# A transformer layer on eight cores: new opening, extra matmuls around the feed-forward's front, key weights in pairs, late modulation two steps later

**Profiler page.** One profiled execution on the slowest core, in us unless ns is written; L12 is line 12 of the kernel. 1 busy time (PEld: TensorE's weight loads), 2 busy tenths in 40 slices (PEclk: granted clock), 3 DMA queues, 4 the chain that ended last, 5 costly groups with the idle time before them and its releaser, 6 DMA issues.

```text
span 264.6 us, 3369 instructions; the slowest of 8 cores (263.3 to 264.7 us)
## 1 busy us (share of the span) xinstructions
PE 239.1 (90%) x1304; PEld 139.8 (53%) x1304; DVE 126.6 (48%) x224; ACT 91.3 (35%) x181; POOL 25.9 (10%) x42
## 2 busy tenths in 40 slices
PE   2289999999989999899999997994899999999994
PEld 0066776668755488475785753441233233446562
DVE  0634777667427984684565978404960100001002
ACT  4614233223843076975218646441200000000000
POOL 5013000003000914000000000000000000000000
PEclk9999999999999999999999999997588888888888
DMA  7999999999999999999999999999999999999921
GB/s 182 298 325 325 341 330 328 340 322 313 311 346 344 338 320 342 324 318 333 332 323 349 352 338 343 331 343 344 341 344 332 330 337 322 349 338 355 315 108 40
DMA packets 16307, 83.66 MB, mean 316 GB/s; under 512 B 2157, under 2 KB 2830, under 8 KB 8868
## 3 DMA queue, kind: packets, MB, share of 16 engines
q1 hardware_dynamic: 12552, 65.42, 74.7%
q0 software_dynamic: 3200, 17.63, 19.6%
q10 hardware_dynamic: 540, 0.40, 0.5%
HBM read 83.12 MB, written 0.33 MB: 315 GB/s over the span
## 4 chain that ended last, share of the span: by engine, by line
PE 73%; DMA 12%; ACT 5%; DVE 5%; issue 2%; SPq 1%; ACTq 0%; DVEq 0%
PE ps L1071 19%; PE ps L1358 18%; PE ps L1369 9%; DMA main<-ada_e_dram 9%; DMA xs<-xT_dram 4%; PE ps L1082 3%; PE ps L1235 3%; PE ps L1288 3%; PE ps L1026 3%; PE ps L1092 2%; PE ps L1146 2%; PE ps L1155 2%; PE ps L1173 1%; PE ps L1184 1%; PE ps L1163 1%
## 5 line engine op out<-in xcount | busy, mean ns | idle before, releaser
L1071 PE MATMUL ps<-whi,hhi 128*128 128x512 f32 x96 | 40.0, 416 | 1.2 <-ACT VB L620 1.2
L1071 PE MATMUL ps<-whi,hlo 128*128 128x512 f32 x96 | 37.6, 392 | 0.0
L1071 PE MATMUL ps<-wlo,hhi 128*128 128x512 f32 x96 | 37.5, 391 | 0.0
L502 ACT ACTIVATE whi<-wraw 128x512 fp32r<-128x512 f32 (+1 forms) x20 | 14.3, 713 | 29.2 <-PE ps L1071 20.0
L1071 PEld LDWEIGHTS ps<-whi,hhi 128*128 128x128 f32 x96 | 18.0, 188 | 11.9 <-issue 6.1
L763 DVE TENSOR_TENSOR wlo<-wraw,whi 128x512 fp32r<-128x512 f32 (+1 forms) x20 | 17.1, 854 | 13.0 <-ACT whi L502 13.0
L1004 DVE TENSOR_TENSOR actn<-ps,sil 128x512 f32<-128x512 f32 (+1 forms) x3 | 1.9, 647 | 40.2 <-ACT sil L709 40.2
L1071 PEld LDWEIGHTS ps<-whi,hlo 128*128 128x128 f32 x96 | 18.0, 188 | 4.1
L1071 PEld LDWEIGHTS ps<-wlo,hhi 128*128 128x128 f32 x96 | 18.1, 188 | 3.1
L781 DVE SCALAR_TENSOR_TENSOR acc_l<-ring_a,silc,acc_l 128x1024 f32<-128x1024 f32 x12 | 16.4, 1368 | 0.5
L781 DVE SCALAR_TENSOR_TENSOR acc_l<-ringe,silc,acc_l 128x1024 f32<-128x1024 f32 x12 | 15.4, 1283 | 1.9 <-DMA ringe<-ada_p_dram 1.3
(11 more groups left out here) (200 smaller groups left out, 400.6 us busy)
## 6 DMA issues: line engine op xcount, KB each, us to landing
main<-ada_e_dram SPq DMA_DIRECT2D x8, 1024.0 KB, 21.9
ring_a<-ada_p_dram POOLq DMA_DIRECT2D x6, 1024.0 KB, 14.4
ringe<-ada_p_dram POOLq DMA_DIRECT2D x6, 1024.0 KB, 11.8
main<-wq_dram SPq DMA_DIRECT2D x4, 1024.0 KB, 26.4
main<-w_dram SPq DMA_DIRECT2D x4, 1024.0 KB, 15.9
main<-wo_dram SPq DMA_DIRECT2D x4, 1024.0 KB, 19.9
ringz<-gu_dram SPq DMA_DIRECT2D x4, 1024.0 KB, 27.0
main<-gu_dram SPq DMA_DIRECT2D x4, 1024.0 KB, 21.0
```

The costliest lines, as they stand in the source:

```text
L502: nc.scalar.activation(split(0, w), raw_slot(w), ACT.Copy).then_inc(s_whi, 1)
L1071: mm = MM(bank[:, :], H[h][:, kk, P * t:P * t + P], split(p, w)[:, c0:c0 + 512], start=(kk == 0 and i == 0), stop=(kk == KD - 1 and i == 2))
```

**Timings so far.**

| what | value |
|---|---|
| time, median of 3 runs | 267.01 us (266.65 to 267.68) |
| profiled execution: its time, its span | 266.89 us, 264.7 us |
| spans of the 8 cores | 263.3 to 264.7 us |
| TensorE matmul busy | 239.1 us (90%) |
| VectorE, ScalarE busy | 126.6 us, 91.3 us |
| moved by DMA | 83.66 MB, mean 316 GB/s |
| share of TensorE in the chain that ended last | 73% |
| longest DMA in that chain | `main<-ada_e`, 9% of the span |

**Reference program.**

```python
mod = silu(c) @ w_ada + b_ada                       # six vectors of 1024
sh_m, sc_m, gt_m, sh_f, sc_f, gt_f = split(mod, 6)
h = rmsnorm(x, g_mix) * (1 + sc_m) + sh_m           # 512 tokens x 1024
proj = h @ w_in                                     # queries, keys, values, gates
# MoBA heads (8) and NSA heads (8, in 2 groups): masked softmax attention
x = x + gt_m * (concat([o_a, o_b]) @ w_out)
h = rmsnorm(x, g_ffn) * (1 + sc_f) + sh_f
gate, up = split(h @ w_gu, 2)                       # 2 x 2816 columns
x = x + gt_f * ((silu(gate) * up) @ w_down)
```

**Modification.** The sum of squares is made by TensorE: VectorE adds the squares in four pairs, and a matrix of ones (64 columns) is multiplied with each pair's sum in both halves of the array, which leaves the sum on all partitions. ScalarE's square root and VectorE's reciprocal then work on 128x512; the step that turned a 128x4 result into a row by matmuls is gone. The copy of the bias rows is ahead of the reciprocal. The transposition of the core's own tokens moves from ahead of the first step into the second. The late modulation's block `h` is loaded when block `h + 2` of `ada_e` is used (it was `h`) and added two steps later. Key and value weights come in pairs, one DMA for two steps. Ahead of the feed-forward, `keep_warm` adds matmuls whose result nobody reads; the multiplication by the scale is done before 1/rms is there; the transposed result is copied in two halves, with a wait for each.

```diff
+        sq2 = lambda i: (acc_l[:, 0:SEQ], acc_l[:, SEQ:2 * SEQ], mod0[:, :], xof[:, :])[i]
...
-        LATE_AT = [(ring_a[:, i // 2, D * (i % 2):D * (i % 2) + D]) for i in range(4)]
-        LATE_AT += [VA[:, 2 * i:2 * i + 2, :].rearrange("p j n -> p (j n)") for i in range(2)]
+        LATE_AT = [VA[:, 2 * i:2 * i + 2, :].rearrange("p j n -> p (j n)") for i in range(2)]
+        LATE_AT += [(ring_a[:, i // 2, D * (i % 2):D * (i % 2) + D]) for i in range(4)]
...
-            return (s_kv[w % 4], 16 * (w // 4 + 1)) if w < KD else (s_kv[4 + (w - KD) % 8], 16 * ((w - KD) // 8 + 1))
...
-        def raw_free(w):
...
-            if w < KD:
-                return w - 3
-            return (5, 6, 6, 7, 8, 8)[w - KD - 2] if w < KD + 8 else w - 7
+            p = w // 2
+            return (s_kv[p % 2], 16 * (p // 2 + 1)) if w < KD else (s_kv[2 + p % 4], 16 * ((w - KD) // 8 + 1))
...
+        def pair_slot(p):
+            if p < KD // 2:
+                return wraw[:, 2 * (p % 2):2 * (p % 2) + 2, :].rearrange("p i n -> p (i n)")
+            i = p % 4
+            return (KTb[:, :, :].rearrange("p j n -> p (j n)") if i == 0 else
+                    wraw_all[:, 2 * PH_W[1] * (i - 1):2 * PH_W[1] * i])
...
+        def pair_free(p):
...
+            if p < KD // 2:
+                return 2 * p - 2
+            return (6, 7, 8)[p - KD // 2 - 1] if p < KD else 2 * p - 6
...
-            def keyval(w):
-                if KD <= w < KD + 2:
+            def keyval(p):
+                if p == KD // 2:
...
-                elif w >= 4:
-                    sp.wait_ge(s_wlo, raw_free(w))
-                sp.dma_start(raw_slot(w), wkv1[w] if w < KD else wkv2[w - KD]).then_inc(raw_sem(w)[0], 16)
+                elif p >= 2:
+                    sp.wait_ge(s_wlo, pair_free(p))
+                sp.dma_start(pair_slot(p), wkv1[p] if p < KD // 2 else wkv2[p - KD // 2]).then_inc(raw_sem(2 * p)[0], 16)
...
-            keyval(1)
...
-                keyval(kk)
-            keyval(KD)
-            keyval(KD + 1)
+                if kk % 2 == 0:
+                    keyval(kk // 2)
+            keyval(KD // 2)
...
-                    keyval(KD + 2 * j)
-                    keyval(KD + 2 * j + 1)
+                    keyval(KD // 2 + j)
...
-                keyval(2 * KD + j)
-            for j in range(4):
-                keyval(2 * KD + 4 + j)
+                if j % 2 == 0:
+                    keyval(KD + j // 2)
+            keyval(KD + 2)
+            keyval(KD + 3)
...
-                pool.wait_ge(s_used, h + 1)
+                pool.wait_ge(s_used, h + 3)
...
-                    pool.wait_ge(s_lc, (2, 7)[i])
+                    pool.wait_ge(s_lc, (4, 7)[i])
...
-            late(0)
...
-            for h in range(1, 8):
+            for h in range(6):
...
+            late(6)
+            late(7)
...
-            nc.scalar.activation(xst[:, 0, :], ps[2][:, 0:4], ACT.Sqrt, bias=eps[:, :], scale=1.0 / D
+            nc.scalar.activation(rsb[:, :], ps[2][:, :], ACT.Sqrt, bias=eps[:, :], scale=1.0 / D
...
-            act.wait_ge(s_rsp, 1)
-            nc.scalar.activation(rsb[:, :], ps[3][:, :], ACT.Copy).then_inc(s_rsb, 1)
...
-                if kk == 0:
+                if kk == 2:
...
-            act.wait_ge(s_lc, 6)
+            act.wait_ge(s_lc, 2)
...
-            act.wait_ge(s_h2p, 1)
-            nc.scalar.activation(h2T[:, :, :].rearrange("p (h j) t -> p j h t", h=2),
-                                 ps[5][:, :].rearrange("p (j h t) -> p j h t", h=2, t=TOK), ACT.Copy
-                                 ).then_inc(s_h2T, 1)
+            for c in range(2):
+                act.wait_ge(s_h2p, c + 1)
+                nc.scalar.activation(h2T[:, :, :].rearrange("p (h j) t -> p j h t", h=2)[:, 2 * c:2 * c + 2, :, :],
+                                     ps[5 + c][:, 0:256].rearrange("p (j h t) -> p j h t", h=2, t=TOK),
+                                     ACT.Copy).then_inc(s_h2T, 1)
...
-            for kk in range(1, KD):
-                dve.wait_ge(s_sq, kk + 1)
-                if kk == 1:
-                    TT(rsb[:, :], buf4[:, 0, :], buf4[:, 1, :], ALU.add).then_inc(s_sqd, 2)
-                else:
-                    dve.wait_ge(s_sqd, kk)
-                    TT(rsb[:, :], rsb[:, :], buf4[:, kk % 4, :], ALU.add).then_inc(s_sqd, 1)
+            for i in range(KD // 2):
+                dve.wait_ge(s_sq, 2 * i + 2)
+                TT(sq2(i), buf4[:, 2 * i % 4, :], buf4[:, 2 * i % 4 + 1, :], ALU.add).then_inc(s_sqd, 2)
...
-            dve.wait_ge(s_silc, 1)
-            dve.wait_ge(s_pre, 1)
-            dve.wait_ge(s_xstd, 1)
-            nc.vector.reciprocal(xst[:, 1, :], xst[:, 0, :]).then_inc(s_xrec, 1)
-            rows_out(0)
...
+            dve.wait_ge(s_silc, 1)
+            dve.wait_ge(s_pre, 1)
+            dve.wait_ge(s_xstd, 1)
+            nc.vector.reciprocal(rsb[:, :], rsb[:, :]).then_inc(s_rsb, 1)
+            rows_out(0)
...
-                late(kk - 1)
+                if kk >= 3:
+                    late(kk - 3)
...
-            late(7)
+            late(5)
...
+            late(6)
...
-            mod_late(V_GTM, ADA)
-            late(8)
+            late(7)
...
-            late(9, 10)
+            mod_late(V_GTM, ADA)
+            late(8, 9)
...
-            late(11)
+            late(10)
...
+            dve.wait_ge(s_modl, 4)
+            for c in range(2):
+                c_ = slice(256 * c, 256 * c + 256)
+                dve.wait_ge(s_x1, c + 1)
+                TT(h2[:, 1, c_], x1[:, c_], modl(V_SCF)[:, c_], ALU.mult).then_inc(s_h2a, 1)
...
-            dve.wait_ge(s_modl, 4)
-            for c in range(2):
-                c_ = slice(256 * c, 256 * c + 256)
-                STT(h2[:, 1, c_], x1[:, c_], small[:, 18:19], modl(V_SCF)[:, c_], ALU.mult, ALU.mult
-                    ).then_inc(s_h2a, 1)
...
-                TT(h2[:, 1, c_], h2[:, 1, c_], modl(V_SHF)[:, c_], ALU.add).then_inc(s_h2, 1)
+                STT(h2[:, 1, c_], h2[:, 1, c_], small[:, 18:19], modl(V_SHF)[:, c_], ALU.mult, ALU.add
+                    ).then_inc(s_h2, 1)
...
-            pe.wait_ge(s_sqd, KD)
-            for i in range(4):
-                mm = MM(ps[2][:, i:i + 1], rsb[:, P * i:P * i + P], ones[:, 0:1], start=True, stop=True)
+            for i in range(KD // 2):
+                pe.wait_ge(s_sqd, 2 * i + 2)
+                for a in range(2):
+                    mm = MM(ps[2][64 * a:64 * a + 64, :], ones[:, :], sq2(i), start=(i == 0), stop=(i == KD // 2 - 1))
...
-            pe.wait_ge(s_xrec, 1)
-            for i in range(4):
-                mm = MM(ps[3][:, P * i:P * i + P], view(xst[:, 1, i:i + 1], [[0, P]]), ident, start=True, stop=True)
-            mm.then_inc(s_rsp, 1)
...
-            for kk in range(KD // 2):
-                for a in range(2):
-                    k = kk + KD // 2 * a
-                    mm = MM(ADA[64 * a:64 * a + 64, P * kk:P * kk + P], xs[:, k, OWN], ident, start=True, stop=True)
-            mm.then_inc(s_bvp, 1)
+            def own_tokens():
+                for kk in range(KD // 2):
+                    for a in range(2):
+                        k = kk + KD // 2 * a
+                        mm = MM(ADA[64 * a:64 * a + 64, P * kk:P * kk + P], xs[:, k, OWN], ident, start=True, stop=True)
+                mm.then_inc(s_bvp, 1)
...
+                    if b == 3 and kk == 1:
+                        own_tokens()
...
-                    reduce_late(V_GTM, ADA)
...
-                elif kk == 7:
+                elif kk == 4:
+                    reduce_late(V_GTM, ADA)
+                if kk == 7:
...
+            def keep_warm(n):
...
+                for i in range(n):
+                    for a in range(2):
+                        MM(ps[3][64 * a:64 * a + 64, :], ones[:, :], mod0[:, :], start=True, stop=True)
...
+            keep_warm(2)
...
+            keep_warm(1)
...
-                mm = nc.tensor.transpose(ps[5][:, P * j:P * j + P], h2[:, 1, P * j:P * j + P], ident)
-            mm.then_inc(s_h2p, 1)
+                mm = nc.tensor.transpose(ps[5 + j // 2][:, P * (j % 2):P * (j % 2) + P], h2[:, 1, P * j:P * j + P], ident)
+                if j % 2:
+                    mm.then_inc(s_h2p, 1)
...
-            pe.wait_ge(s_h2T, 1)
...
+                    if f in (0, 2):
+                        pe.wait_ge(s_h2T, f // 2 + 1)
...
+    wide = lambda w: w.reshape(w.shape[0] // 2, 2, P, w.shape[2]).transpose(0, 2, 1, 3).reshape(w.shape[0] // 2, P, -1)
+    wkv1, wkv2 = wide(wkv1), wide(wkv2)
...
```

More of the change, by code:

```diff
@@ L104, in layer @@
         small = sb("small", [P, 64])
-        xst = sb("xst", [P, 2, 4])
         kstat = sb("kstat", [P, 3, 4, 12])
@@ L216, in layer @@
         s_ap = [sem(f"ada_p{i}_in") for i in range(4)]
-        s_kv = [sem(f"wkv{i}_in") for i in range(12)]
+        s_kv = [sem(f"wkv{i}_in") for i in range(6)]
         s_m = [sem(f"main{i}_in") for i in range(4)]
@@ L221, in layer @@
         s_out, s_last = sem("out_done"), sem("last_in")
```

(10 more changed lines are left out.)

**Outcome.** Run time went up by 2.4%.

The changed kernel took 273.3 us where the one before took 266.9 us: ratio 1.0237, 95% interval 1.0203 to 1.0272. That is 2.4% slower, against a forecast of 263.0 us. Times and ratios, here and in the experiments, leave out executions in which some cores of a die ran at a lower granted clock, of the changed kernel six of eight (0.86 to 0.87 against 0.96 to 0.98 on the other cores, 281 to 286 us), so this ratio rests on two executions, 273.24 and 273.37 us.

The account below looks back on a forecast made before the run. TensorE was taken to bound the kernel nearly everywhere, with DMA full beside it. Gains of 2.5 us (first phase) and 2.2 us (feed-forward) made 4.7 us, less some 0.7 us for new waits: 263.0 us, range 259.8 to 266.2.

Parts of the forecast that it names:

- some 0.7 us for waits newly met: Whole kernel: deduction of some 0.7 us from the summed gain of 4.7 us, for waits the change newly meets.
- strongest way to the other side: ada_e's loads and second phase: paired weights' wait and late loads meeting its weights cause stalls, half-speed restarts, 269 us; slower 0.06.
- The opening: Before the first step: earlier sums and dropped row-making matmuls offset by a 3.2 us reciprocal; start within a microsecond of before.
- The first phase: At the fifth ada_e load: 1 us of waiting and 1.5 us of half-speed matmuls saved, 2.5 us in all.
- The norm in front of the feed-forward: One VectorE pass less after the reciprocal and a split copy bring the feed-forward's first matmul some 1.2 us forward.
- The added matmuls: Feed-forward's first window: TensorE kept awake regains up to 1.3 us, less what an earlier fall to clock 0.81 takes.
- The end: After 254 us DMA is at share 0.07, so some 6 us can be gained before the last weights set the end.
- The weights in pairs: On SyncE: a wait for step two's low split stands ahead of ada_e's loads; part of the 269 us case.

**Why the prediction was wrong.**

The prediction was 263.0 us, faster by 4 us; measured were 273.3 us, slower by 6.4 us.

The main cause is one wait that the change made and the prediction did not follow; the step that failed is its term of "some 0.7 us for waits newly met". The first phase has eight blocks, so "two steps later" makes late blocks 6 and 7 wait for the use of blocks that lie in the second phase, the queries' first two steps. The load of block 6 was issued at 75.9 us and landed at 86.2 us. VectorE, which had to add it ahead of the next key sums and low splits, stood for 13.3 us. TensorE came out of the second phase 9.7 us later. SyncE waited for TensorE's step and then for VectorE's addition of late block 8, so DMA fell to 211 and 152 GB/s in the windows from 95 to 109 us and moved 4.1 MB less from 70 to 120 us, and the feed-forward's last weights landed at 264 us. Two loads released earlier, with nothing else touched, took the kernel from ratio 1.0237 to 0.9925; the whole late part put back, to 0.9876; and the late part alone in the kernel before made 1.0328.

The prediction did see that late loads were pushed into the second phase, and named it, together with a wait from the weights in pairs, as its strongest way to the other side, with 269 us and 0.06 for slower. But it took it for late loads that "meet its weights", a contest for bandwidth. It was a wait of one engine in its own order, and it was to be read from two lines of the diff: the load's wait and the place of the addition.

The Trainium skill, TensorE: Matmul & The Clock Gate, Architectural detail, calls VectorE's queue a strict FIFO. The trace agrees: for 13.3 us nothing ran on VectorE, though ScalarE had the next key block's squares and the next high split ready by 74.1 us.

Point by point:

- The opening was to be unchanged within 1 us, as the longer reciprocal eats what the sums save. For the start this held: the first step's matmuls began at 24.0 us against 24.1 us. The reciprocal of 512 elements took 3.35 us where I estimated 3.2 us from rows of 32 elements and 1. But TensorE's clock came out of it otherwise, which the next point tells.
- The first phase was to win 2.5 us, 1 us of waiting and 1.5 us of half-speed matmuls at the fifth `ada_e` load, by some 1 MB less of late loads. This step failed as well: it went from 49.7 us (first matmul to queries) to 50.2 us. The wait for `ada_e` did go; with the late part alone in the kernel before, the phase took 48.3 us, 1.4 us less. Two things took that back. The own tokens' transposition now lies in the phase, 1.0 us. And TensorE, which was busy with the row-making matmuls while 1/rms was made, now has nothing to do for 3.6 us and starts the phase at half clock (its first matmuls after the stop; then a window of the kernel before, core 4, and two of the changed one, core 0):

```profile
21.03 0.58 PE L1039 MATMUL ps<-shp,mixT 128*128 128x1 f32 x4 [3.63 <-DVE mixT L741]
```

```profile
24.00:27.00 3.00, 3.00 (x25) 2.16 (x27) 2.52 (x5) 0.96 (x2) 0.00 (x0) 1.00 1.02 322
```

```profile
24.00:27.00 3.00, 3.00 (x10) 2.52 (x10) 1.08 (x4) 0.01 (x1) 0.00 (x0) 0.50 0.97 301
27.00:30.00 3.00, 3.00 (x11) 1.87 (x14) 1.50 (x2) 0.95 (x2) 0.00 (x0) 0.50 1.05 354
```

Before, the clock was 1.00 from 24 to 30 us on all eight cores, and in the changed kernel 0.50 to 0.86 from 24 to 27 us on all eight. The four cores on which it was still below 1.00 from 27 to 30 us reached the queries at 74.7 to 76.1 us, the other four at 72.8 to 73.7 us. The half-speed matmuls that were to be won back had been read from one core: from 40 to 44 us the clock before was 0.57 on that one and 1.00 on the seven others. No run put the old opening back alone, so what the new one costs by the clock is read from these cores and not measured.

- The norm in front of the feed-forward was to win 1.2 us. From the third phase's first matmul to the feed-forward's it went from 76.2 us to 74.6 us, 1.6 us, and it was 74.6 us without the added matmuls too.
- The added matmuls were to bring 1.0 us. They brought 1.7 us (264.5 us against 266.2 us without them, the late part put back in both): the first 88 matmuls took 21.41 us and not 22.91 us. The Trainium skill, TensorE: Matmul & The Clock Gate, What's actually happening, says that the throttled clock (1.2 GHz) is the default and that activity releases the full one (2.4 GHz). The rows agree: 0.50 after the norm's chain with TensorE mostly idle, 1.00 where the added matmuls filled it. With the late part put back the sum comes out: 0.9 us lost up to the queries, 1.6 us won by the norm and 1.7 us by the added matmuls make 2.4 us, from 266.9 to 264.5 us.
- The end was to allow for 6 us of gain before the weights set it. That was reckoned with DMA full all the way; the 4.1 MB missing from the second phase are 12 us of DMA and used up more than that.
- The weights in pairs were feared for a wait in SyncE's order. With them in and the late part put back the kernel was faster by 1.2%, so they are not the cause; what they bring or cost alone was not measured.

**What to carry to other kernels.**

When a load's release is moved by n steps, write down for the last n items what count they now wait for: here two of eight ran over the phase's end and waited for steps of the next phase. And look where the consumer stands in its engine's order: a side task may wait, but what stands behind it waits too, and with it the queue that feeds the next stage. A DMA that is full end to end hides how little room there is: here a hole of 4.1 MB in the middle came back at the end, and a faster clock there gave nothing. And when matmuls are taken away from a stretch in which TensorE waits for another engine, look at its clock behind the stretch: here the opening without the row-making matmuls started the first phase at 0.50 to 0.86 where it had been 1.00.

**What I had not expected of the hardware.**

- The clock in the feed-forward. In the kernel before it was 0.81 on the profiled core; in the changed kernel's profiled execution 1.00 on the core that ended last, with a mean of 0.97 over the span on all eight. With the late modulation put back, the mean was 0.98 to 0.99 on one die and 0.93 to 0.94 on the other. Cores at either clock ended within 3 us of each other (259.5 to 262.4 us), the cores at the higher clock waiting for weights and the others for TensorE. What decides the clock of a die in one execution no run here shows.
- VectorE's reciprocal is 6.5 ns for each element of a partition (3.35 us for 512), where its addition of the same size took 0.70 us. A root and a reciprocal on 512 columns (0.70 and 3.35 us) cost more than the row-making matmuls (2.08 us) and the copy (0.60 us) that they replaced; the first step began no earlier for it, though VectorE's chain of sums was cut from seven additions to four.
